# Retention weight refills one at a time, sample casts and scores moved, the final stage two tiles later: a hybrid decoder layer on 8 cores

## The diff under test

The gain of the first norm comes as one row and is spread over the partitions by a matmul; x loads are issued without the pauses of before and the first weight loads sooner; ACT's statistics of x tiles, and DVE's norms, come an item earlier. In the memory attention the sample softmax is spread: maximum at the end of step g=1, exponential in g=2, its transpose into a half of bank 7, the two quads of g=2 after the value matmuls. The first two items of the memory projection are worked within attention step 15, with temporaries in other places. In the retention the refills are issued at g=1 and g=2 of the following head, the four sample casts stand between the evacuations, the sample scores go to the end of step g=0 in a piece of bank 6, and the first four sample loads come later. In the last stage the sample work of the end comes up to two items sooner, w_out is loaded two items sooner, the final tiles begin two odd items later (10 in between the items instead of 12, 7 after them instead of 5), and DVE's scaling of a tile comes after the additions of the next one.

```diff
             pe.matmul(bank[0][:, 0:64], lhsT=svt, rhs=idf[0:64, 0:64], start=True, stop=True).then_inc(*svec_mm.up())
+            pe.wait_ge(*g_in.at('x'))
+            pe.wait_ge(*pool_const.at())
+            for j in range(2):
+                ins = pe.matmul(bank[1 + j][:], lhsT=onef, rhs=grow[:, j * 512:(j + 1) * 512], start=True, stop=True)
+            ins.then_inc(*gx_mm.up())
...
@@ -549,19 +562,13 @@
                 if not last:
                     pe_mq(pe, i + 1)
                     pe_mg(pe, i + 1, 0)
-                if g == 2:
-                    pe.wait_ge(*s_p.at(h))
-                    pe.wait_ge(*pt_out.at(i - 1))
-                    for m in range(2):
-                        ins = pe.transpose(out=bankh[6][:, m * 128:(m + 1) * 128], in_=Ps[:, m * 128:(m + 1) * 128], identity=idb[:])
-                    ins.then_inc(*sp_tr.up(h))
                 if last:
+                    pe_pgroup(pe, 2, 0)
+                    pe_pgroup(pe, 2, 1)
                     pe_quad(pe, h, 6)
...
                         pe_msq(pe, h + 1)
-                    pe_quad(pe, h, 2 * g)
-                    pe_quad(pe, h, 2 * g + 1)
+                    if g == 2:
+                        pe.wait_ge(*s_p.at(h))
+                        for m in range(2):
+                            ins = pe.transpose(out=bankh[7][:, 512 + m * 128:512 + (m + 1) * 128], in_=Ps[:, m * 128:(m + 1) * 128], identity=idb[:])
+                        ins.then_inc(*sp_tr.up(h))
+                    else:
+                        pe_quad(pe, h, 2 * g)
+                        pe_quad(pe, h, 2 * g + 1)
                 else:
...
@@ -589,6 +602,9 @@
                         ins = pe.matmul(bank[4 + e][:], lhsT=Vp[:, m, h * 256 + e * 128:h * 256 + (e + 1) * 128], rhs=mpt[i % 2][:, m * 512:m * 512 + 512],
                                         start=m == 0, stop=m == 1)
                     ins.then_inc(*av_mm.up(i, e))
+                if g == 2:
+                    pe_quad(pe, h, 4)
+                    pe_quad(pe, h, 5)
             pe_sfin(pe, 3)
...
         def pe_ssc(pe, h):
             pe.wait_ge(*sr_rot.at(h, 1))
+            for d in range(2):
+                ins = pe.matmul(bank[6][:, 384:512], lhsT=rS[:, d, 1, :], rhs=rS[:, d, 0, :], start=d == 0, stop=d == 1)
+            ins.then_inc(*rss_mm.up(h))
+        def pe_skt(pe, h):
             if h > 0:
                 pe.wait_ge(*ot_out.at(4 * h - 1, 1))
-            for d in range(2):
-                ins = pe.matmul(bank[7][:, 0:128], lhsT=rS[:, d, 1, :], rhs=rS[:, d, 0, :], start=d == 0, stop=d == 1)
-            ins.then_inc(*rss_mm.up(h))
-        def pe_skt(pe, h):
-            pe.wait_ge(*rss_out.at(h))
             for d in range(2):
                 ins = pe.transpose(out=bankh[7][:, d * 128:(d + 1) * 128], in_=rS[:, d, 1, :], identity=idb[:])
             ins.then_inc(*kts_tr.up(h))
...
                     pe_st(pe, s - 1, 3)
                 if g == 1:
-                    pe_ssc(pe, h)
+                    pe_skt(pe, h)
                 pe_qk(pe, s, 1, 0)
-                if g == 1:
-                    pe_skt(pe, h)
                 pe_qk(pe, s, 1, 1)
                 if s > 0:
                     pe_out(pe, s - 1)
...
                     pe_svg(pe, h)
                 pe_sc(pe, s)
+                if g == 0:
+                    pe_ssc(pe, h)
                 if s > 0:
...
                             pe_st(pe, 15, 2 + c)
+                        if c < 4:
+                            pe_sample(pe, 60 + c)
                         if c == 2:
                             pe_out(pe, 15)
-                        if c >= 2 and c < 6:
-                            pe_sample(pe, 58 + c)
                         if c == 6:
                             pe_ot(pe, 15)
                         if c == 7:
                             pe_sss(pe, 3)
-                    elif c % 2 and g < 4:
-                        pe_final(pe, (g - 1) * 4 + c // 2)
-            for t in range(12, NTILE):
+                    elif c % 2 and g < 4 and 4 * g + c // 2 >= 6:
+                        pe_final(pe, 4 * g + c // 2 - 6)
+            for t in range(10, NTILE):
...
+                    act_xstat(act, i - 1)
                 if g == 1 and 2 <= c < 4:
                     t = c - 2
...
-            for t in (2 * i + 4, 2 * i + 5):
+            for t in (2 * i + 6, 2 * i + 7):
                 if t < NTILE:
                     act_xsq(act, t)
...
                     act_mg(act, i + 1, 0)
+                    if g == 2:
+                        act.wait_ge(*s_max.at(h))
+                        act.activation(out=Ps, in_=bank[7][:, 0:256], func=AF.Exp, bias=nm_s, scale=1.0, accum_out=rd_s).then_inc(*s_exp.up(h))
                     act_mg(act, i + 1, 1)
                     if g == 3:
                         act_msq(act, h + 1)
-                if g == 1:
-                    act.wait_ge(*s_max.at(h))
-                    act.activation(out=Ps, in_=bank[7][:, 0:256], func=AF.Exp, bias=nm_s, scale=1.0, accum_out=rd_s).then_inc(*s_exp.up(h))
+                else:
+                    act.wait_ge(*o_nc.end())
+                    act_pgroup(act, 2, 0)
+                    act_pgroup(act, 2, 1)
             act_sfin(act, 3)
...
                         if c == 2 and g == 1 and h > 0:
                             act_sroot(act, h - 1)
-                    for n in range(4 * s - 4, 4 * s):
-                        act_sample(act, n)
+                    act_sample(act, 4 * s - 4)
                 if g == 1:
...
                 if s > 0:
                     act_squares(act, s - 1)
-                for c in range(3):
-                    act_vg(act, s, c)
+                    act_sample(act, 4 * s - 3)
+                act_vg(act, s, 0)
+                if s > 0:
+                    act_sample(act, 4 * s - 2)
+                act_vg(act, s, 1)
+                if s > 0:
+                    act_sample(act, 4 * s - 1)
+                act_vg(act, s, 2)
                 act_kt(act, s)
                 act_vg(act, s, 3)
...
             act_state(act, 15, 0)
             act_state(act, 15, 1)
+            act_sample(act, 60)
             for g in range(5):
                 n = width(g)
...
-                                act_sample(act, n2)
+                        if c < 3:
+                            act_sample(act, 61 + c)
                         if c == 2:
                             act_squares(act, 15)
                         if c == 6:
...
             dve.tensor_scalar(out=hbg[:], in0=bg, scalar1=0.5, scalar2=None, op0=ALU.mult).then_inc(*dve_const.up('svec'))
-            dve.wait_ge(*g_in.at('x'))
+            dve.wait_ge(*gx_mm.at())
+            for j in range(2):
+                ins = dve.tensor_copy(out=gaux[:, j * 512:(j + 1) * 512], in_=bank[1 + j][:])
+            ins.then_inc(*dve_const.up('gain'))
+            dve.wait_ge(*dve_const.at('gain'))
             dve_xnorm(dve, 0)
             dve_xnorm(dve, 1)
...
                     dve_xnorm(dve, 4)
-                if i < 6:
-                    dve_xnorm(dve, 2 * i + 5)
+                    dve_xnorm(dve, 5)
                 if i == 7:
                     dve.wait_ge(*sc_mm.at())
                     dve.tensor_copy(out=scT.rearrange("p c r -> p (c r)"), in_=bank[7][:, 0:256]).then_inc(*sc_out.up())
...
+        def dve_pgroup(dve, b, q):
+            c, g = q // 5, q % 5
+            n = width(g)
+            y = bank[(2 * q) % 6][:, 0:n]
+            dve.wait_ge(*gl_out.at(b, q))
+            dve.wait_ge(*y_mm.at(b, q))
+            if b == 1:
+                dve.scalar_tensor_tensor(out=mgd[:, c, sl(g)], in0=t_gl[q % 4][:, 0:n], scalar=1.0, in1=y, op0=ALU.add, op1=ALU.mult).then_inc(*y_out.up(b, q))
+            else:
+                if q >= 2:
+                    dve.wait_ge(*merged.at(b, q - 2))
+                dve.scalar_tensor_tensor(out=t_y2[q % 2][:, 0:n], in0=t_gl2[q % 4][:, 0:n], scalar=1.0, in1=y, op0=ALU.add, op1=ALU.mult).then_inc(*y_out.up(b, q))
...
                 if i < 15:
                     dve_mg(dve, i + 1, 0)
-                if g == 2:
-                    dve.wait_ge(*sp_tr.at(h))
-                    dve.wait_ge(*mz.at())
-                    if h > 0:
-                        dve.wait_ge(*sc_sum.at(h - 1, 7))
-                    for m in range(2):
-                        ins = dve.tensor_copy(out=diag(pms, m), in_=four(bankh[6][:, m * 128:(m + 1) * 128]))
-                    ins.then_inc(*sp_out.up(h))
                 dve.wait_ge(*pt_tr.at(i))
...
                     if g == 3:
                         dve_msg(dve, h + 1)
-                if g == 1:
-                    dve.wait_ge(*sc_sum.at(h, 3))
-                    dve.tensor_reduce(out=nm_s, in_=bank[7][:, 0:256], axis=AX.X, op=ALU.max, negate=True).then_inc(*s_max.up(h))
+                if i == 15:
+                    dve_pgroup(dve, 2, 0)
+                    dve_pgroup(dve, 2, 1)
+                if g == 2:
```

(108 more changed lines are left out.)

71 lines of the change are left out of this document (33 added, 38 removed).

## The program it belongs to

```python
h = rms_norm(x, norm_g)                       # (B, L, 1024)
z = h @ w_in                                  # 1024 -> 13312, split in 11 parts
# branch A, retention: 4 heads of 256, chunks of 128
q = rotary(rq, pos); k = rotary(rk, pos) / 16
s = (qc @ kc.T) * inner;  o = s @ vc + (qc @ S) * q_dec
S = S * chunk_dec + (kc * k_dec).T @ vc       # the samples start from state_ret
o = o * rsqrt(mean(o*o) + EPS) * ret_norm_g
y_ret = (o * silu(rg)) @ w_ret_o
# branch B, gated convolution of width 3
y_conv = (cb * conv3(cc * cu) * silu(cg)) @ w_conv_o
# branch M, 4-head attention into 256 memory tokens (the samples: each its own cache)
p = softmax(qm @ mem_k.T / 16);  y_mem = ((p @ mem_v) * silu(mg)) @ w_mem_o
# merge, output projection, residual, final norm
merged = sigmoid(g0) * y_ret + sigmoid(g1) * y_conv + sigmoid(g2) * y_mem
y = rms_norm(x + merged @ w_out, final_norm_g)
```

## The kernel as it stood

| what | value |
|---|---|
| median of three runs | 1347.61 us (1346.79 to 1350.13) |
| the profiled execution's own time | 1347.19 us |
| its span (slowest core; the others 1321.2 to 1343.6) | 1345.2 us |
| PE busy | 1192.3 us, 89% |
| DVE, ACT, POOL busy | 563.1, 475.8, 381.1 us |
| chain that ended last | PE 75%, DMA 10%, DVE 5%, issue 5%, ACT 4% |
| first 40.6 us: PE busy, DMA share | 14.51 us, 0.90 |
| 40.6 to 94.7 us: PE busy | 45.99 of 54.10 us |
| memory attention, 433 to 620 us: PE busy | 160.38 of 187.00 us |
| a head's end in retention, 822 to 845 us: PE busy, DMA share | 15.15 of 23.00 us, 0.87 |
| the last 41.2 us: PE busy | 24.62 us |
| start of DVE's additions for the last four tiles | 1320.52, 1325.51, 1330.51, 1335.50 us |
| PE work of those tiles and the one before, back to back | 17.57 us for five |
| PE's single wait in the attention for DVE's L1268; its longest for a block of w | 4.5 us, 5.5 us |

### Profiler output for the unedited kernel

How to read it: one execution, slowest core, us unless ns; L and a number is a source line. 1 busy time by engine, 2 the same in 40 slices (tenths; PEclk the granted TensorE clock), 3 DMA queues, 4 the chain that set the end, 5 groups by cost and what they waited for, 6 DMA issues and landing times.

```text
span 1345.2 us, 22499 instructions; the slowest of 8 cores (1321.2 to 1345.2 us)
## 1 busy us (share of the span) xinstructions
PE 1192.3 (89%) x7434; PEld 621.2 (46%) x7434; DVE 563.1 (42%) x970; ACT 475.8 (35%) x1060; POOL 381.1 (28%) x471
## 2 busy tenths in 40 slices
PE   3789999999999898897999898797897897699985
PEld 2345454445545444443444454454554553244452
DVE  2554444432222444453121465564564562233333
ACT  3443333221222343341222354564563553222221
POOL 2332222211000100101333454444544452323221
PEclk9899999999999999998999999899898898889998
DMA  8453112213555577563111256257347336613322
GB/s 219 125 119 64 32 32 37 57 34 73 97 97 102 111 125 124 102 119 74 32 32 32 47 157 152 84 163 165 93 134 167 111 102 133 153 74 109 110 95 94
DMA packets 46333, 133.87 MB, mean 100 GB/s; under 512 B 5514, under 2 KB 8522, under 8 KB 41356
## 3 DMA queue, kind: packets, MB, share of 16 engines
q0 software_dynamic: 10080, 56.63, 24.6%
q1 hardware_dynamic: 36140, 75.80, 18.0%
HBM read 160.06 MB, written 28.98 MB: 141 GB/s over the span
## 4 chain that ended last, share of the span: by engine, by line
PE 75%; DMA 10%; DVE 5%; issue 5%; ACT 4%; POOL 1%; SPq 0%; DVEq 0%; ACTq 0%; POOLq 0%
PE bank L344 67%; DMA work<-sret 5%; DMA work<-wb 2%; DMA mgd<-xp 2%; PE bank L706 1%; ACT work L969 1%; DMA w<-wb 1%; PE bank L670 1%; PE bank L589 1%; PE bank L654 1%; PE bank L545 1%; DVE work L1383 1%; DVE work L1262 1%; PE bank L572 1%; ACT work L939 1%
## 5 line engine op out<-in xcount | busy, mean ns | idle before, releaser
L344 PE MATMUL bank<-hT,w 128*128 128x512 bf16 (+1 forms) x3520 | 699.7, 352 | 43.8 <-ACT work L1017 24.0
L344 PEld LDWEIGHTS bank<-hT,w 128*128 128x128 bf16 x3520 | 320.6, 100 | 367.0 <-issue 63.0
L344 PE MATMUL bank<-ob,w 128*128 128x512 bf16 (+1 forms) x960 | 200.0, 352 | 7.2 <-DVE work L1422 3.9
L344 PEld LDWEIGHTS bank<-ob,w 128*128 128x128 bf16 x960 | 88.1, 99 | 99.3 <-issue 11.6
L344 PE MATMUL bank<-w,hT 128*128 128x512 bf16 (+1 forms) x576 | 129.7, 369 | 3.1 <-DVE work L1245 3.1
L917 ACT ACTIVATE work<-bank,hbg 128x512 f32<-128x512 f32 (+1 forms) x80 | 49.9, 624 | 189.3 <-PE bank L344 189.3
L1537 POOL TENSOR_TENSOR ob<-work 128x512 bf16<-128x512 f32 (+1 forms) x40 | 44.2, 1104 | 168.7 <-DVE work L1193 130.2
L344 PEld LDWEIGHTS bank<-w,hT 128*128 128x128 bf16 x576 | 55.5, 98 | 52.2 <-issue 4.8
L1459 POOL DMA_DIRECT2D w<-wb x36 | 21.0, 582 | 200.1 <-PE bank L344 138.6
L344 PE MATMUL bank<-work,mgd 128*128 128x512 bf16 x272 | 63.4, 390 | 15.2 <-DMA work<-wb 15.2
L1593 POOL TENSOR_TENSOR work<-work 128x512 bf16<-128x512 f32 x32 | 40.7, 1272 | 117.7 <-DVE work L1335 117.7
(11 more groups left out here) (157 smaller groups left out, 1399.7 us busy)
## 6 DMA issues: line engine op xcount, KB each, us to landing
w<-wb POOLq DMA_DIRECT2D x36, 1024.0 KB, 8.5
work<-sret SPq DMA_DIRECT2D x64, 256.0 KB, 3.9
nrs<-work SPq DMA_DIRECT2D x64, 256.0 KB, 2.6
mgd<-xp SPq DMA_DIRECT2D x16, 512.0 KB, 9.0
work<-cmk POOLq DMA_DIRECT2D x16, 512.0 KB, 10.5
work<-cmv POOLq DMA_DIRECT2D x16, 512.0 KB, 6.2
work<-xp SPq DMA_DIRECT2D x16, 512.0 KB, 4.3
yp<-work SPq DMA_DIRECT2D x16, 512.0 KB, 2.9
```

Source lines behind the costliest of these rows:

```text
L344: ins = pe.matmul(out, lhsT=lhs(k), rhs=rhs(k), start=k == 0, stop=k == 7)
```

## Forecast, written ahead of the run

PE was taken to bound the kernel, with about 1192 us of work hardly changing and 153 us idle to win from; the removed waits summed to 76 us, taken as 66, giving 1282 us, range 1262 to 1302.

## On the chip

Change in run time: -5.8%.

The kernel after takes 1270.12 us (median) against 1347.2 us for the kernel before in the same session: ratio 0.9421, 95% interval 0.9399 to 0.9444. The span of the slowest core fell from 1345.2 to 1267.5 us, and the cores drew together: 1260.2 to 1267.5 us where they had spread from 1321.2 to 1345.2 us. One of the four executions took 1477.3 us, with four cores at a granted clock of 0.81 to 0.82; such slow executions, which other runs have too, are counted in the medians but not in the ratios.

The account below looks back on a forecast made before the run.

Parts of the forecast that it names:

- 21 of 24 us: Retention, head ends: single weight loads and spread casts remove 21 of 24.0 us of PE's waits for the gate evacuation.
- strongest rival: Retention: mid-head single refills delay sample states, PE stops 4 us each time, tail grows two tiles; 1355 us; slower: 0.03.
- 10 for the mask: Retention: sample scores no longer wait for the mask within a row of PE work; 10 of 12.2 us.
- 15 us for w_out: Last stage: the later start covers PE's 15.2 us wait for w_out; 15 us.
- 7 for the tail: Last stage: with scaling behind the next additions, seven tail tiles take about the time of five; 7 us.
- 4 for the state update: End of the last head: 4 of 8.5 us at the state update, as two loads still meet there.
- 7 from x norms: Start: of 20.1 us waiting for x norms, 9.4 are the first tile's; 7 us of the rest go.
- 3 from the smaller load of the gain: Start: the smaller gain load saves 3 us.
- 9 us were forecast: Memory attention: 5 of 7.8 us at the transposed probabilities, and 4 us where the projection begins.
- The discount: Whole kernel: sum of 76 us cut to 66, as removed waits often reappear and the slowest core need not gain all.

## Afterwards

### Why the prediction was right in its time, and which of its terms were not

**The time.** 1282 us was forecast, with 1262 to 1302, and the kernel took 1270.12 us, 77 us less than before. Nearly all of that is idle time of PE: 152.9 us before, 80.7 us after, 72.2 us less where the terms of the forecast added up to 76. The main cause is in the retention, 45.3 of 77.7 us in the two traces: PE no longer waits 24.0 us for the evacuation of the gate behind late sample states, nor 12.2 us for the mask of the sample scores, and its matmuls run at the full clock. The second is in the last stage, 32.0 us, where the wait of 15.2 us for w_out is gone and the final tiles follow each other at PE's pace.

**The end of a head.** The prediction said that two weight loads at once make the sample states late, that ACT stands before a cast with PE's evacuation behind it, and that single loads and spread casts together take 21 of 24 us off. PE's wait for that evacuation went from 24.0 to 0.6 us. With both put back PE stood 7.49 us at a head's end behind two casts that had waited 6.74 and 5.57 us for states. In its best execution that kernel took 1294.6 us, 27 us more than with the refills alone put back; in its median, 1299.42 us, there is also a long stretch at a granted clock of 0.81 that no wait explains. But either cure would have done most of it: with the double refills alone put back the kernel took 1267.84 us and the retention the same 327.10 us, and with the casts in one row alone put back 1274.28 us and 336.9 us. With double refills the state of a cast is as late in either order (the casts start at 837.21 and 837.05 us). It is harmless where the evacuation that PE needs has gone ahead of the cast (831.20 us), and harmful where it stands behind it (839.26 us). The Trainium skill, DMA: Bandwidth & Descriptors, section "Issuing engines are not separate DMA queues", says that DMAs of different issuing engines run on the same 16 engines and interleave. The trace with the double refills alone agrees: from 816 to 845 us, a stretch with two weight loads of POOL, SP's state loads took 6.0 us to land (median), and 3.5 us over the whole stage.

**The slower end.** The prediction's strongest rival was that single loads in the middle of a head delay the states, at 4 us of PE per step. In the retention of the changed kernel ACT waited for no state. The 1355 us given for it don't follow from its terms: six steps of 4 us and two tiles of 3.5 us are 31 us, which on top of the forecast gives 1313 us.

**The term that was left out: the clock.** The retention was to give 31 us (21 for the evacuations, 10 for the mask) and gave 45.3. Idle time fell by 33.3 us, close to the forecast; the other 12.0 us are the same matmuls running faster, 328.40 us of busy time before and 316.42 after, with the granted clock of the stage 0.94 and then 1.00. The sum counted a wait at its own length. Before the change, after the 3.42 us wait for the mask the next 5.7 us ran at 0.50, the lower of the two levels (1.2 GHz):

```profile
864.60:870.30 5.70, 5.70 (x20) 2.89 (x21) 1.99 (x5) 1.21 (x5) 1.89 (x1) 0.50 0.01 3
```

With the sample scores alone put back the kernel took 1282.12 us; the four waits of 12.2 us in all made the stage 16.1 us longer, 6.2 us of it busy time. The Trainium skill, TensorE: Matmul & The Clock Gate, section "What's actually happening", says that the array's clock is halved by default and released by activity; these rows agree. Over the whole kernel the clock gave little: PE's busy time fell by 12.0 and 4.9 us in the last two stages and rose by 3.9 us in the attention and 7.5 us in the start, 3.8 us of that for the added matmuls of the gain.

**The last stage.** Forecast: 15 us for w_out, 7 for the tail, 4 for the state update, 26 in all. In the traces it gave 32.0, of which 27.1 us are idle time and 4.9 us faster matmuls. With this stage alone put back the kernel took 1300.13 us, with 15.3 us of waiting for w_out, 8.8 us at the state update and final tiles 5.0 us apart; the change has no wait for w_out, 4.8 us before a late sample cast, and tiles 3.45 us apart, so that the seven tiles behind the items take 33.5 us where five took 32.8. The prediction put 4 of 8.5 us for the state update, and 3.7 came. Two weight loads still meet there: they are issued at 1065.41 and 1067.25 us, and the late cast waits 7.32 us for its state.

**The start, the step that was wrong.** 10 us were to come, 7 from x norms and 3 from the smaller load of the gain. The two traces show 4.4 us lost up to the attention. The change was described as bringing the statistics of x an item earlier; it doesn't, as the call with i - 1 and the tile number 2i + 6 name the same tiles as before. What moved is DVE's norm of the odd tile, from behind the item's product to ahead of it, and the product now waits for POOL's power of that tile. The pitch of these items was 9.5 us before, 10.5 us after, and 9.5 us again with that order alone put back, where the stretch from PE's first block of matmuls to its last transpose of x took 67.20 us in place of 71.30. PE's wait for the norms stayed at 19.2 of 20.1 us; behind the first tile it rose from 10.7 to 16.2 us. The smaller gain load brought nothing that shows: the first transpose of x began at 14.77 us against 14.88, behind a longer wait for the identity (7.4 us against 4.9) and 3.78 us of matmuls that spread the gain. The earlier weight loads go with a gain: the 5.5 us wait for the second block of weights is gone, and the same stretch, 69.82 us before the change, is 67.20 us with everything changed but the order of the norms. So by the last transpose the changed kernel was 1.0 us late (95.03 against 94.05). The other 3.4 us, in the convolution behind the norms, lie in matmuls that ran at a lower clock (0.80 and 0.89 in two stretches of 8 and 16 us where before it was 1.00); no run tells why.

**The attention.** 9 us were forecast and 4.8 came. PE's idle time fell by 8.7 us, but not by the waits that were counted, and 3.9 us went back into slower matmuls (busy time 280.8 to 284.7 us). The 7.8 us at the transposed probabilities were taken away, but the spread softmax put 8.9 us in four waits of about 2.2 us at its own transpose; in DVE's list the reciprocal and scaling now come right before it in the same step. The 4.5 us at the last step are gone, where two items of the projection now begin early, and so are 6.3 of 10.6 us in front of the matmuls whose bank the query evacuation frees. No run put a part of this stage back, so these causes are read from the two traces and not shown one by one.

**The discount.** The terms added up to 76 us; 10 were taken off for waits that show up elsewhere and for a slowest core that need not gain all. The start and the attention came 18.6 us short, though less by removed waits that came back than by new ones at the odd norm and at the samples' transpose, and by slower matmuls; the retention and the last stage came 20.3 us over, 16.9 us of it from the clock that no term held. And the slowest core gained more than the others: the largest span fell by 77.7 us, the smallest by 61.0. That the sum of the terms, 76, lies so near to the 77.7 us of the traces is luck, two errors of opposite sign; the terms for the evacuations, the mask, w_out, the tail and the state update were right for the reasons given.

### What to carry to other kernels

In an engine that works a fixed list, the wait of an instruction is paid by those behind it: put what waits for a late load behind what the critical engine needs, and then the load itself may stay late (two weight loads at once, 15.2 us to land, cost nothing here). When two cures act on one jam, try each alone: here either would have done most of it. And price a wait of TensorE at its length plus the slower work behind it, and an added operation in a tight item at what its own inputs make it wait: one norm moved ahead of a product cost about 1 us in each of five items.

### What was not expected of the hardware

A wait of 3.4 us was followed by 5.7 us at a granted clock of 0.50, and a wait of 7.4 us by only 3.2 us at 0.53: how long the slow spell lasts behind a wait doesn't follow the length of that wait. Part of it can pass within the wait: over the longer one the granted clock was already down to 0.75 in the mean.

```profile
835.90:843.70 7.80, 0.41 (x9) 0.13 (x6) 0.00 (x0) 2.74 (x12) 0.34 (x2) 0.75 0.82 243
843.70:846.90 3.20, 3.16 (x32) 3.19 (x33) 2.09 (x5) 0.49 (x2) 3.20 (x3) 0.53 0.02 5
```

In the retention before the change, the slower matmuls made up 12.0 us beside 33.3 us of removed idle time. And the cores differed by what they waited for from DMA: before the change the waits for the gate evacuation, for w_out and at the last state update were 24.0, 15.2 and 8.5 us on the slowest core and 12.5, 10.0 and 4.0 us on the fastest of the same execution, 21.2 us of the 24.0 us between their spans. With these waits gone or shorter the spread of the spans is 7.3 us.
